# Inner-layer products of an MLP taken in pairs: seven block products on TensorE, their operand sums on GpSimd

**Profile.** The page is one execution under the profiler, slowest core; times in us unless marked ns, Lnnn a source line. Parts: engine busy times, 40 slices in busy tenths (PEclk is TensorE's granted clock), DMA queues, the critical chain, the costliest instruction groups (busy, mean ns, idle before and its releaser), DMA issues.

```text
span 2222.2 us, 36421 instructions
## 1 busy us (share of the span) xinstructions
PE 2175.7 (98%) x14750; PEld 2111.7 (95%) x14750; DVE 1451.5 (65%) x1890; ACT 815.2 (37%) x1075; POOL 23.2 (1%) x39
## 2 busy tenths in 40 slices
PE   8999999999999999999999999999999999999997
PEld 8998788989999999999998998998999999999996
DVE  8877675795656556555667776666655565656555
ACT  5323541662223222322335555434232232223234
POOL 0000000000000000000000000000000000000001
PEclk9999999999999999999999999999999999999999
DMA  4334224501111111111121111101111111111112
GB/s 178 113 101 129 93 73 136 177 20 57 38 57 38 57 38 57 45 50 47 47 64 60 44 43 50 44 10 39 57 48 47 57 38 57 38 57 38 57 38 98
DMA packets 59124, 140.59 MB, mean 63 GB/s; under 512 B 6416, under 2 KB 30640, under 8 KB 59056
## 3 DMA queue, kind: packets, MB, share of 16 engines
q1 hardware_dynamic: 52720, 121.84, 17.4%
q0 software_dynamic: 3888, 14.16, 2.1%
q10 hardware_dynamic: 2448, 3.64, 0.5%
HBM read 120.62 MB, written 18.99 MB: 63 GB/s over the span
## 4 chain that ended last, share of the span: by engine, by line
PE 86%; DVE 8%; ACT 2%; DMA 2%; issue 2%; SPq 1%; DVEq 0%; POOL 0%; ACTq 0%; POOLq 0%
PE acc L664 52%; PE ms L1073 16%; PE acc L1073 12%; PE ms L664 2%; DVE TT L1915 2%; PE acc L913 1%; DVE XL L1918 1%; DMA WR<-in_w_mlp 1%; DVE WL L1915 1%; DVE HB L1918 1%; DVE X L1915 1%; DVE XL L1915 0%; DMA WR<-in_w_stream 0%; DMA Z<-z_scratch 0%; PE acc L928 0%
## 5 line engine op out<-in xcount | busy, mean ns | idle before, releaser
L1915 DVE TENSOR_TENSOR X<-X,acc 128x1056 f32<-128x1056 f32 (+1 forms) x288 | 342.9, 1192 | 297.0 <-PE acc L664 296.8
L664 PE MATMUL acc<-HL,WH 128*128 128x352 f32 x1536 | 499.7, 325 | 0.0
L664 PE MATMUL acc<-HH,WH 128*128 128x352 f32 x1536 | 498.1, 324 | 0.7 <-DVE X L1915 0.7
L664 PE MATMUL acc<-HH,WL 128*128 128x352 f32 x1536 | 497.1, 324 | 0.0
L1272 ACT ACTIVATE WH<-WR 128x512 fp32r<-128x512 f32 x288 | 177.7, 626 | 598.7 <-DMA WR<-in_w_mlp 291.0
L1915 DVE TENSOR_TENSOR WL<-WR,WH 128x512 fp32r<-128x512 f32 (+1 forms) x339 | 258.9, 765 | 188.7 <-ACT WH L1272 165.2
L664 PE MATMUL acc<-XH,WH 128*128 128x352 f32 x1072 | 354.6, 331 | 12.6 <-ACT XP L1512 2.5
L664 PE MATMUL acc<-XL,WH 128*128 128x352 f32 x1072 | 344.9, 322 | 0.0
L664 PE MATMUL acc<-XH,WL 128*128 128x352 f32 x1048 | 338.0, 323 | 0.0
L664 PEld LDWEIGHTS acc<-HH,WH 128*128 128x128 f32 x1536 | 290.7, 189 | 2.5 <-DVE X L1915 0.6
L664 PEld LDWEIGHTS acc<-HL,WH 128*128 128x128 f32 x1536 | 287.8, 187 | 1.3
(11 more groups left out here) (403 smaller groups left out, 3621.9 us busy)
## 6 DMA issues: line engine op xcount, KB each, us to landing
WR<-in_w_mlp SPq DMA_DIRECT2D x128, 512.0 KB, 3.6
WR<-in_w_stream POOLq DMA_DIRECT2D x27, 512.0 KB, 4.1
WR<-in_w_stream SPq DMA_DIRECT2D x24, 512.0 KB, 3.6
X<-in_x_t SPq DMA_DIRECT2D x8, 528.0 KB, 9.2
LA<-in_x_t SPq DMA_DIRECT2D x24, 176.0 KB, 2.5
xz_scratch<-LA SPq DMA_DIRECT2D x24, 176.0 KB, 1.8
X<-xz_scratch SPq DMA_DIRECT2D x8, 528.0 KB, 6.6
out_y_t<-X SPq DMA_DIRECT2D x12, 352.0 KB, 2.4
```

The lines of the kernel that those rows point to most:

```text
L664: return pe.matmul(out, lhs, rhs, start=start, stop=stop)
L1915: return dve.tensor_tensor(out, a, b, op)
```

**Starting point.**

| | before |
|---|---|
| median of 3 runs | 2224.75 us (2222.99 to 2227.5) |
| the profiled execution | 2224.07 us, span 2222.2 us |
| PE busy | 2175.7 us (98%) |
| PEld busy | 2111.7 us (95%) |
| VectorE (DVE) busy | 1451.5 us (65%) |
| ScalarE (ACT) busy | 815.2 us (37%) |
| GpSimd (POOL) busy | 23.2 us (1%) |
| DMA | 140.59 MB, mean 63 GB/s |
| mean granted TensorE clock | 0.993 |

**Reference program.**

```python
def channel_mixer(x, g_norm, w_up, w_down):
    h = jnp.square(jax.nn.relu(rmsnorm(x, g_norm) @ w_up))
    return h @ w_down

for layer in range(DEPTH):
    ...
    yp = yp + channel_mixer(yp, norm_mlp[layer], w_up[layer], w_down[layer])
    ys = ys + channel_mixer(ys, norm_mlp[layer], w_up[layer], w_down[layer])
```

**Patch.** The steps are taken two by two (seven turns of each MLP, g = 0 and 1 in a turn); the first and last steps of an MLP keep the plain down product. The two down products of a turn become one product over four inner tiles, split in halves of tokens, inner tiles and outputs, in seven blocks of 48 matmuls of 264 columns, in the order S1, S4, A11, S2, S3, A22, A12. Each block is two units (one for each k) of a 512-column weight and a 528-column hidden operand. After each block VectorE adds four half tiles into X. The sums of the weights (10 of 128x512 a turn) and of the hidden parts (8 of 128x528) are made on GpSimd. A second pair of raw buffers (WD) takes the weights of g = 1. The tables of ScalarE's logarithm and exponential are asked for ahead of their use, and the order of the ring and of some entry work is changed.

```diff
--- before.py
+++ after.py
-RING_AT = (3072, 3584, 0)
+RING_AT = (0, 3584, 3072)
 F0, F1 = 1, 0
 A11, S1, S2, S4, S3, A12, A22 = range(7)
+D_S1, D_S4, D_A11, D_S2, D_S3, D_A22, D_A12 = range(7)
+D_BLOCK = ((1, 1), (0, 1), (0, 0), (0, 1), (1, 1), (1, 0), (0, 0))
+UP_AT = ((1, 0, 2, 1, 0, 2, 1), (0, 1, 2, 0, 1, 2, 1))
+PAIR_AT, REST_AT, END_AT = (0, 2, 1), (0, 2, 1, 0), (3, 4, 5, 6)
...
+PAIR_MARKS, PAIR_EVS, PAIR_UNITS = 35, 28, 14
+TURNS = HG // 2 - 1
...
+        RAWS = (WR, WD)
+        W_A11, W_A12 = ([w[:, F0, c * UNIT:(c + 1) * UNIT] for w in RAWS] for c in range(2))
+        W_A21, W_A22 = ([w[:, F1, c * UNIT:(c + 1) * UNIT] for w in RAWS] for c in range(2))
+        W_SUM = (cst[:, :], sum1[:, :])
+        D_A11_AT, D_A21_AT = ([w[:, F0, c * UNIT:(c + 1) * UNIT] for w in RAWS] for c in range(2))
+        D_A12_AT, D_A22_AT = ([w[:, F1, c * UNIT:(c + 1) * UNIT] for w in RAWS] for c in range(2))
+        B_MS, B_01, B_23, B_45 = ms[:, :, 0:XB], glb[:, 0:2, 0:XB], glb[:, 2:4, 0:XB], glb[:, 4:6, 0:XB]
+        B_X, B_Y, B_Z = (B_MS, B_01), (B_01, B_45), (B_45, B_MS)
+        B_PAIR = (B_MS, B_45, B_23, B_01)
...
+        HID = (tuple(tuple(TT[:, u, c * XW:(c + 1) * XW] for c in range(2)) for u in range(2)),
+               (tuple(HV0[:, c * XW:(c + 1) * XW] for c in range(2)),
+                tuple(pieces(HB[:, u:u + 2, :])[:, 3 * XW:4 * XW] for u in (0, 4))))
...
+        def pair_h(part, d):
+            return pieces((HH, HL)[part][:, 0:2, :])[:, d % 3 * XW:(d % 3 + 1) * XW]
+
+        def pair_at(d):
+            return PAIR_AT[d % 3]
+
+        def pair_mark(d):
+            return d // 2 * 5 + (5 if d % 2 else 1)
...
+        def pair_source(d):
+            return (W_SUM, W_SUM, D_A11_AT, W_SUM, D_A21_AT, D_A22_AT, D_A12_AT)[d // 2][d % 2]
+
+        def pair_h_source(d):
+            p, k = d // 2, d % 2
+            return (HID[0][k][1], HID[1][k][1], HID[0][k][0], HID[0][k][1], HID[0][k][0], HID[0][k][1], HID[1][k][0])[p]
+
...
+                with sp.Fori(0, TURNS) as i:
+                    n, units = i * 8 + 4, i * TURN_UNITS
+                    load_after(0, F0, n, units + (A12 + 1))
+                    load_after(0, F1, n + 1, units + (A22 + 1))
+                    load_after(1, F0, n + 2, units + (UP_UNITS + A12 + 1))
+                    load_after(1, F1, n + 3, units + (UP_UNITS + A22 + 1))
+                    load_after(0, F0, n + 4, units + (2 * UP_UNITS + 2 * D_S3 + 1))
+                    load_after(1, F0, n + 6, units + (2 * UP_UNITS + 2 * D_S3 + 2))
+                    load_after(0, F1, n + 5, units + (2 * UP_UNITS + 2 * D_A12 + 1))
+                    load_after(1, F1, n + 7, units + (2 * UP_UNITS + 2 * D_A12 + 2))
...
+            def mlp(layer):
+
+                def w_sum(out, a, b, op):
+                    return pool.tensor_tensor(out, a, b, op).then_inc(pair_w_sum, 1)
+
+                def h_sum(out, a, b, op):
+                    return pool.tensor_tensor(out, a, b, op).then_inc(pair_h_sum, 1)
+
+                def turn(i):
+                    raws, u, w, h = i * 32 + 32, i * TURN_UNITS + 2 * UP_UNITS, i * W_SUMS, i * H_SUMS
+                    sq, ready = i * 4 + FT * layer, i * PAIR_UNITS + H_COUNT * layer
+                    for k in range(2):
+                        pool.wait_ge(h_sq, sq + k + 1)
+                        h_sum(HID[0][k][1], HID[0][k][1], HID[0][k][0], ALU.subtract)
+                    for k in range(2):
+                        pool.wait_ge(raw_in[k][F0], 16 * HG * layer + raws)
+                        pool.wait_ge(raw_in[k][F1], 16 * HG * layer + raws)
+                        w_sum(W_SUM[k], D_A21_AT[k], D_A22_AT[k], ALU.add)
+                        w_sum(D_A21_AT[k], D_A11_AT[k], D_A21_AT[k], ALU.subtract)
+                    for k in range(2):
+                        pool.wait_ge(u_ready[layer], u + 2 * D_S1 + k + 1)
+                        pool.wait_ge(pair_w_sum, W_SUMS * TURNS * layer + w + 2 * k + 2)
+                        w_sum(W_SUM[k], D_A22_AT[k], D_A21_AT[k], ALU.subtract)
+                        pool.wait_ge(pair_w_sum, W_SUMS * TURNS * layer + w + 2 * k + 5)
+                        w_sum(W_SUM[k], D_A12_AT[k], W_SUM[k], ALU.subtract)
+                    for k in range(2):
+                        pool.wait_ge(h_ready, ready + 2 * D_S1 + k + 1)
+                        pool.wait_ge(h_sq, sq + k + 3)
+                        h_sum(HID[0][k][1], HID[1][k][1], HID[0][k][1], ALU.subtract)
+                    for k in range(2):
+                        pool.wait_ge(u_ready[layer], u + 2 * D_S4 + k + 1)
+                        w_sum(W_SUM[k], D_A22_AT[k], D_A21_AT[k], ALU.subtract)
+                    for k in range(2):
+                        pool.wait_ge(h_ready, ready + 2 * D_A11 + k + 1)
+                        pool.wait_ge(pair_h_sum, H_SUMS * TURNS * layer + h + k + 3)
+                        h_sum(HID[0][k][0], HID[0][k][1], HID[0][k][0], ALU.subtract)
+                    for k in range(2):
+                        pool.wait_ge(h_ready, ready + 2 * D_S2 + k + 1)
+                        pool.wait_ge(pair_h_sum, H_SUMS * TURNS * layer + h + k + 5)
+                        h_sum(HID[0][k][1], HID[1][k][0], HID[0][k][1], ALU.subtract)
+
+                with pool.Fori(0, TURNS) as i:
+                    turn(i)
+
+            mlp(0)
+            mlp(1)
...
+                def pair(units, evs, hiddens):
+
+                    for d in range(PAIR_UNITS):
+                        p, k = d // 2, d % 2
+                        pe.wait_ge(u_ready[layer], units + (d + 1))
+                        pe.wait_ge(h_ready, hiddens + (H_COUNT * layer + d + 1))
+                        high, low = (halves(pair_h(part, d)) for part in range(2))
+                        at = pair_at(d)
+                        for q in range(4):
+                            if k == 0:
+                                if p:
+                                    pe.wait_ge(evict[layer], evs + (4 * (p - 1) + q + 1))
+                                elif q in (0, 3):
+                                    pe.wait_ge(evict[layer], evs - (1 if q else 2))
+                            for h in range(2):
+                                for j, (w, x) in enumerate(((WH, high), (WH, low), (WL, high))):
+                                    last = pe.matmul(B_PAIR[q][:, h, :], ring(w, at)[:, q * P:(q + 1) * P], x[:, h, :],
+                                                     start=p in (D_S1, D_A11, D_A12) and k == 0 and j == 0,
+                                                     stop=p in (D_S4, D_A22, D_A12) and k == 1 and j == 2,
+                                                     skip_group_check=True)
+                            if k == 1 or q == 3:
+                                last.then_inc(mark[layer], 1)
...
+                with pe.Fori(0, TURNS) as i:
+                    units, evs, snaps = i * TURN_UNITS + UP_UNITS, i * TURN_EVS + UP_EVS, i * 6 + 3
+                    up(1, units, evs, snaps)
+                    pair(units + UP_UNITS, evs + UP_EVS, i * PAIR_UNITS)
+                    up(0, units + (UP_UNITS + PAIR_UNITS), evs + (UP_EVS + PAIR_EVS), snaps + 3)
...
+        ROOTS = "natural_log_exp_and_others"
...
+                act.preload_act_table_set(ROOTS)
...
+                    w_hi(0)
+                    x_hi(0)
+                    w_hi(1)
+                    x_hi(1)
+                    squared(1, 0, i * 2 + 2, None)
+                    w_hi(2)
+                    x_hi(2)
+                    squared(1, 1, None, i * TURN_EVS + 2 * UP_EVS)
+                    w_hi(3)
+                    x_hi(3)
+                    w_hi(4)
...
+                        unit_lo(layer, pair_at(d), u + (UP_UNITS + d + 1), pair_source(d))
+
+                    def x_lo(d):
+                        dve.wait_ge(h_hi, hs + (d + 1))
+                        tt(pair_h(1, d), pair_h_source(d), pair_h(0, d).bitcast(F32), ALU.subtract).then_inc(h_ready, 1)
+
+                    def add(p, q):
+                        dve.wait_ge(mark[layer], m + (UP_MARKS + 5 * p + q + 2))
+                        a, c = D_BLOCK[p]
+                        x = halves(X[:, 4 * a + q, c * XW:(c + 1) * XW])
+                        tt(x, x, B_PAIR[q], ALU.add).then_inc(evict[layer], 1)
...
+                    second_relu(0, m - UP_MARKS)
+                    up_lo(layer, 1, S1, u + 2)
+                    up_lo(layer, 1, S2, u + 3)
+                    up_sum(layer, 1, S4, sums, None, u + 2)
+                    up_lo(layer, 1, S4, u + 4)
+                    up_lo(layer, 1, S3, u + 5)
+                    up_lo(layer, 1, A12, u + 6)
+                    c12(1, m, n)
+                    c22(1, m)
+                    up_lo(layer, 1, A22, u + 7)
+                    w_lo(0)
+                    x_lo(0)
+                    c11(1, m)
+                    first_relu(1, e)
+                    w_lo(1)
+                    x_lo(1)
+                    second_relu(1, m)
```

(237 more changed lines are left out.)

307 lines of the change are left out of this document (140 added, 167 removed).

**Outcome.** Run time stayed within half a per cent, up by 0.37%.

The changed kernel takes 2233.05 us (median of 12 runs, 2224.83 to 2244.38) against 2224.68 us of the kernel before in the same sessions: a ratio of 1.0037, with a 95% interval of 1.0021 to 1.0052. It is a little slower.

The account below looks back on a forecast made before the run. TensorE was taken to bound the kernel where the change acts. From 2224.75 us, fourteen turns each saving 5.5 us less 4.3 us lost gave 2208 us; the forecast was 2209 us, with 2165 to 2255 us to hold it 8 times in 10.

Parts of the forecast that it names:

- The saving: In the joint down products: two plain ones, 46.40 us a turn, become 40.9 us; 77 us over fourteen turns if TensorE never waited.
- The place of the loss: Head of each pair: late reload, six GpSimd sums, rounding, subtraction and adds start the second S4 unit near 13 us, not 8.8.
- the later blocks barely fitting: Blocks after the pair's head: about 5 to 5.6 us of VectorE work against 5.84 us of TensorE.
- The size of the loss: Head of each pair: 4.3 us lost a turn, with 512-column sums at about 1.37 us and a subtraction at 0.69 us.
- The rival named: GpSimd's sums and VectorE's subtractions hold each other up: 8 us a turn, near 2260 us; slower by over 0.2% had chance 0.34.
- Half a microsecond in each later block: Part of the rival: each block after the pair's head loses this, beside a head wait growing to 6 us.
- the earlier table loads: ScalarE's tables, loaded ahead of use: may add little; no figure was given in the sum.
- the sign: Whole kernel: chances 0.56 faster by over 0.2%, 0.10 within 0.2%, 0.34 slower by over 0.2%.

**Why the prediction was wrong.**

**The cause.** The kernel got slower, by 0.37%, since a turn (two steps) lost more at the head of its pair, the joint down product, than the seven-product form saves. A turn without stops takes 82.0 us, as a run showed in which GpSimd's sums were replaced by fourteen short writes each and did not wait for the load that lands last (2132.28 us for the kernel); two steps before took 87.32 us. The changed kernel's turn takes 89.06 us. The 7.1 us in between come from six GpSimd sums in a row behind weights that land as the pair begins, and from the sums and VectorE's subtractions holding each other up: with writes in place of the sums, nearly as long but almost without reads, the subtractions were back at 0.70 us and a turn took 86.8 us, or 86.1 us where TensorE's clock did not fall behind the stops. Times 14 turns, the loss over the kernel before is 14 x 1.74 = 24 us; the kernel lost only 8.4 us, as time came back outside the turns.

**The saving: right.** The prediction took 46.40 us of plain down products to become 14 x 2.92 = 40.9 us, 77 us in 14 turns. The turn without stops is 87.32 - 81.97 = 5.35 us shorter, 75 us in 14.

**The place of the loss: right, the wait less so.** It put the loss at the head of each pair, in the late reload and six sums in a row, with the later blocks barely fitting, and had TensorE wait for the second unit of block S4, near 13 us into the pair instead of 8.8. In the trace TensorE stopped earlier, for 2.29 us in the first unit and for 1.18, 0.72 and 0.73 us in the third, each time for a relu or an add of VectorE that frees PSUM. The second unit of S4, the fourth of the pair, then began 14.8 us into it without a wait of its own, and from there TensorE ran almost unbroken.

**The size of the loss: wrong, and this is the step that failed.** The term "4.3 us lost a turn" measured 7.1 us. "One sum of 352 columns takes 0.95 us there, so 512 columns take about 1.37 us by width", and a subtraction 0.69 us: both were measured while the other engine did nothing of the kind, and were added up as if they would stay so. A lone sum does take 1.29 us. But side by side with VectorE the sums took 1.6 to 1.76 us, the six 9.3 us instead of 8.2, and the subtractions 1.1 to 1.8 us. Of the 7.1 us about 4 us are due to this (an estimate: writes that took 6.0, 6.9 and 8.9 us for the six cost 1.2, 2.1 and 4.1 us of a turn, so six lone sums of 7.7 us would cost 3 us). With the writes of 8.9 us the loss was 4.1 us in turns at full clock, so the predicted 4.3 us fits engines that leave each other alone, though for a somewhat longer series than the 8.2 us predicted. That this kernel took 2203.4 us, near the 2209 us forecast, is partly luck: it too gained outside the turns what the forecast had left out.

The Trainium skill has this rule, on the page "SBUF — State Buffer", section "Who interferes with whom": a VectorE instruction with two SBUF inputs and a GpSimd instruction that reads SBUF exclude each other for the whole instruction, and one with at most one SBUF input, outside its 2-port modes, is not touched. The traces agree: the subtractions were stretched, the adds from PSUM stayed at 0.69 us, and beside writes all stayed at 0.70 us.

**The rival named: right in kind.** The prediction's way to a slower kernel was this holding up, priced at 8 us a turn and 2260 us. The turn lost 7.1 us. Half a microsecond in each later block, which was part of that price, did not occur.

**What it left out: the time outside the turns.** It said that the earlier table loads may add little. In the two profiles the fourteen turns took 26 us more (24 us, and 1.6 us in the first turn of the second MLP), but the span grew by 5.1 us, so about 21 us came back elsewhere: 8.5 us ahead of the first turn of the first MLP, 2.0 us between the MLPs, 5.7 us at the entry of the second and 4.6 us at the end. Some 2.4 us of the 8.5 may be chance: they stood already at 399 us, where the granted clock from 380 to 400 us was 0.74 before and 0.91 after. Without the table requests the kernel took 9.1 us more; where the rest comes from was not tested. With the right loss and no gain outside the turns the sum would have been 2224.68 + 24 = 2249 us. So it is partly luck that 2233.05 us lies within the stated 2165 to 2255 us: two misses partly cancelled in the time, and not in the sign.

**Open.** How much of the loss a better order of the sums would save is not known. The split of the 7.1 us rests on a line through three runs, and the writes replaced all 18 sums of a turn, not only the six at its head; that the loss lies at the head is read from the traces, where TensorE stops only there.

**What to carry to other kernels.**

Work moved to an idle engine is priced with the durations that it will have beside its new neighbour, and so is the neighbour's: a sum on GpSimd is not free for a VectorE that subtracts two SBUF operands. Where an in-order queue holds work that frees a buffer (here the relu and the adds that free PSUM) behind work that waits for late data, the delay reaches TensorE through the buffer, not through the data. A row that got longer in the middle of its stage is read as a wait, though the profile counts it as busy. A mean over turns is looked at turn by turn before it is set against another: here half the turns of one run were 1.4 us longer by the clock alone.

**What the runs showed of the hardware.**

A GpSimd instruction over a single column is held up too: 0.19 us alone, up to 0.71 us beside a VectorE subtraction. Writes of GpSimd left the same subtractions at 0.70 us. Behind TensorE's stops the granted clock can fall to the lower of its two levels (0.61 as the mean of a stretch of 4 us, matmuls 0.22 us apart instead of 0.12); with twenty-one writes for a sum it did so in six of twelve turns, which took 87.5 us against 86.1 us, while the changed kernel's turns took 89.0 us without such a fall and 89.1 us with it.

Neither removal alone gave back the whole: without the late load the turn was 87.01 us, and with twenty-one or fourteen writes for a sum (8.9 or 6.9 us for the six) 86.82 or 84.10 us. With fourteen writes and without the late load it was 81.97 us. The time lost at such a head is not the length of the series but what sticks out beyond the slack, here about 4.8 us of series (an estimate from the three runs with writes).
